# A ten-slot arena shared by attention and experts, tokens moved one lot ahead, and ten constant matmuls before each wait for a lot's weights

### What does this kernel compute?

```python
def rms_norm(x, g):
    xf = x.astype(jnp.float32)
    y = xf * lax.rsqrt(jnp.mean(xf * xf, axis=-1, keepdims=True) + RMS_EPS)
    return (y * g.astype(jnp.float32)).astype(x.dtype)
...
def hier_moe(u, w_group, b_group, w_router, b_router, w_gate, w_up, w_down):
    ...
    g_sel = jnp.argmax(glog, axis=-1)
    ...
    top_p, top_i = lax.top_k(jax.nn.softmax(elog_g, axis=-1), EXPERT_TOPK)
    top_p = top_p / jnp.sum(top_p, axis=-1, keepdims=True)
    expert_id = g_sel[:, None] * EXPERTS_PER_GROUP + top_i
    combine = jnp.sum(jax.nn.one_hot(expert_id, N_EXPERTS, dtype=jnp.float32)
                      * (g_gate * top_p)[..., None], axis=1)

    def chunk(args):
        xc, cc = args
        h = jax.nn.silu(jnp.einsum('nd,edf->nef', xc, w_gate)) * jnp.einsum('nd,edf->nef', xc, w_up)
        h = h * cc[..., None].astype(h.dtype)
        return jnp.einsum('nef,efd->nd', h, w_down)
    ...

def reference(x, norm_mix, ...):
    h = x                                  # (1, 256, 1024) float32
    for layer in range(DEPTH):             # 2 layers
        u = rms_norm(h, norm_mix[layer])
        if layer % 2 == 0:
            h = h + even_mixer(...)        # MLA heads and sliding-window heads
        else:
            h = h + odd_mixer(...)         # MoBA heads and stick-breaking heads
        u = rms_norm(h, norm_ffn[layer])
        h = h + hier_moe(u, ...)           # 32 experts of width 256, two for each token
    return rms_norm(h, norm_final)
```

### What does the change do?

SBUF now holds ten 2 MB slots in one arena. Five of them (5 to 9) are also the tensors of attention (`qk`, `v1`, `v2`, `bias`, `wts`, `pt`, the first layer's constants), and their first expert weights are issued when the last product of attention's heads has been read for. `RING_ORDER` gives the order in which a layer's 48 slot loads go round the ten slots. The tokens of the next lot are moved inside the current one: four products of 512 columns with the one-hot matrix as the stationary side, a copy to `xt` by VectorE and ScalarE, and eight transposes. The token weights are turned there too, into the other half of `wT`. Before the wait for the weights of every lot but the first, PE runs ten products of the identity with constants, 256 columns each, into bank 0, which the lot then overwrites. The loops over lots are written out.

```diff
--- before.py
+++ after.py
-BUILDS = LOTS + 1
-RING = 6
+ARENA = 10
+MIXER = 4
+FIRST = LOT + LOT // 2
+ITEMS = LOTS * FIRST
+RING_ORDER = (0, 1, 2, 9, 5, 6, 7, 8, 3, 4)
+IN_ODD = (3, 4, 0, 1, 2, 9)
+OUT = (3, 4)
+MORE = (0, 1, 2, 9, 3, 4)
...
+class Arena:
+    def __init__(self, nc, ctx):
+        self.t = ctx.enter_context(nc.sbuf_tensor("ring", [P, ARENA, SLOT_COLS], F32))
+        self.landed = [ctx.enter_context(nc.semaphore(f"slot{s}_landed")) for s in range(ARENA)]
+        self.freed = [ctx.enter_context(nc.semaphore(f"slot{s}_freed")) for s in range(ARENA)]
+        self.fills, self.bytes = [0] * ARENA, [0] * ARENA
+        self.at = {}
+    def plan(self, key, slot, transfers):
+        self.bytes[slot] += 16 * transfers
+        self.at[key] = (slot, self.fills[slot], self.bytes[slot])
+        self.fills[slot] += 1
+    def slot(self, key):
+        return self.t[:, self.at[key][0], :]
+    def room(self, sp, key):
+        s, before, _ = self.at[key]
+        if before:
+            sp.wait_ge(self.freed[s], before)
+    def load(self, ins, key):
+        ins.then_inc(self.landed[self.at[key][0]], 16)
+    def arrived(self, eng, key):
+        s, _, total = self.at[key]
+        eng.wait_ge(self.landed[s], total)
+    def done(self, ins, key):
+        ins.then_inc(self.freed[self.at[key][0]], 1)
+    def spent(self, eng, key):
+        s, before, _ = self.at[key]
+        eng.wait_ge(self.freed[s], before + 1)
...
+        qk = area(5, 0, [2 * HEADS, T])
+        qT, kT = qk[:, 0:HEADS, :], qk[:, HEADS:, :]
+        v1, v2 = area(6, 0, [TT, 512]), area(6, TT * 512, [TT, 512])
+        swq, swk = area(6, 2 * TT * 512, [4, T]), area(6, 2 * TT * 512 + 4 * T, [T])
+        cs = area(6, 2 * TT * 512 + 5 * T, [2, BLK])
+        bias, left = area(7, 0, [HEADS, BLK]), area(7, HEADS * BLK, [2, BLK])
+        msk = left[0:HEADS, :, :]
+        wts, pt = area(8, 0, [6, BLK]), area(8, 6 * BLK, [4, BLK])
+        first_layer = area(9, 0, [3 * T + BLK])
+        rows = area(9, 3 * T + BLK, [2, BLK])[0:HEADS, :, :]
+        hot = area(9, 3 * T + 3 * BLK, [BLK])[0:BUCKETS, :]
+        kv_weights = area(9, 3 * T + 4 * BLK, [1024])
+        gfinal = area(OUT[0], 0, [D])
...
+        xt = view(scratch, 0, [D])
+        rt = view(scratch, 0, [16, TT, EXPERTS])
+        xg = view(uT, 0, [KD, P])
+        ys = view(uT, D, [2, HALF])
+        part = view(uT, D, [2, HALF])
...
+        for i in range(3):
+            A.plan(("in", 0, i), i, 1)
+        for i in range(2):
+            A.plan(("out", 0, i), OUT[i], 1)
+        for l in range(DEPTH):
+            if l:
+                for i in range(6):
+                    A.plan(("in", 1, i), IN_ODD[i], 1)
+                for i in range(2):
+                    A.plan(("out", 1, i), OUT[i], 1)
+            for i in range(ITEMS):
+                A.plan(("expert", l, i), RING_ORDER[i % ARENA], 2)
+        A.plan("gfinal", OUT[0], 1)
...
+        class Main(Set):
+            def key(self, g, j):
+                return ("expert", self.l, g * FIRST + j)
+            def weights(self, g, j):
+                return A.slot(self.key(g, j))
+            def landed(self, pe, g, j, it):
+                A.arrived(pe, self.key(g, j))
+            def used(self, ins, g, j):
+                A.done(ins, self.key(g, j))
+            def up_done(self, act, g, it):
+                A.spent(act, self.key(g, LOT - 1))
+            def down_done(self, dve, g, it):
+                A.spent(dve, self.key(g, FIRST - 1))
...
-        def act_lot(act, q, it, it2, odd):
-            s, n = q.use(LOT - 1, odd, it, it2)
-            act.wait_ge(q.freed[s], q.free_base[s] + 1 + n)
+        def by_depth(hf):
+            return xt.rearrange("s (k d) -> s d k", k=KD)[:, HD * hf:HD * (hf + 1), :]
+        def act_tokens(act, q, it):
+            act.wait_ge(q.x_moved, it * 4 + 2)
+            nc.scalar.activation(by_depth(1), bank[3][:, :].rearrange("s (d k) -> s d k", k=KD),
+                                 ACT.Copy).then_inc(q.xt1_ready, 1)
+        def act_lot(act, q, g, it):
+            q.up_done(act, g, it)
             nc.scalar.activation(sil, bank[0][:, 0:FE], ACT.Silu).then_inc(q.silu_ready, 1)
+            if g + 1 < LOTS:
+                act_tokens(act, q, it + 1)
             act.wait_ge(q.y_done, it + 1)
             nc.scalar.activation(ys[:, 0, :], bank[4][:, :], ACT.Copy).then_inc(q.y0_ready, 1)
...
+        def dve_tokens(dve, V, q, it):
+            dve.wait_ge(q.x_moved, it * 4 + 1)
+            V.tensor_copy(by_depth(0), bank[2][:, :].rearrange("s (d k) -> s d k", k=KD)).then_inc(q.xt0_ready, 1)
+        def dve_turned(dve, V, q, g, it):
+            gain = par[:, PAR[f"gffn{q.l}"][0]:PAR[f"gffn{q.l}"][1]]
+            dve.wait_ge(q.w_turned, it + 1)
+            V.tensor_copy(wT[:, g % 2, :], bank[1][:, T:2 * T]).then_inc(q.w_ready, 1)
             for hf in range(2):
+                dve.wait_ge(q.x_moved, it * 4 + (hf + 3))
                 ks = slice(4 * hf, 4 * hf + 4)
+                V.tensor_tensor(xg[:, ks, :], bank[2 + hf][:, :].rearrange("p (k s) -> p k s", k=4),
                                 gain[:, ks].unsqueeze(2).broadcast_to([P, 4, P]), ALU.mult).then_inc(q.x_ready, 1)
+        def dve_lots(dve, V, q, it0):
+            dve_tokens(dve, V, q, it0)
+            dve_turned(dve, V, q, 0, it0)
+            pick(dve, V, q, it0 + 1)
+            for g in range(LOTS):
+                it = it0 + g
+                dve.wait_ge(q.silu_ready, it + 1)
+                V.tensor_tensor(hs, sil, bank[0][:, FE:2 * FE], ALU.mult).then_inc(q.hs_ready, 1)
+                if g + 1 < LOTS:
+                    dve_tokens(dve, V, q, it + 1)
+                dve.wait_ge(q.hs_turned, it + 1)
+                V.tensor_copy(hT[:, :, :], bank[1][:, 0:2 * P].rearrange("p (j s) -> p j s", j=2))\
+                 .then_inc(q.h_ready, 1)
+                if g + 1 < LOTS:
+                    dve_turned(dve, V, q, g + 1, it + 1)
+                if g + 2 < LOTS:
+                    pick(dve, V, q, it + 2)
+                q.down_done(dve, g, it)
+                V.tensor_copy(ys[:, 1, :], bank[5][:, :]).then_inc(q.y1_ready, 1)
+                for hf in range(2):
+                    for tt in range(TT):
+                        dve.wait_ge(q.combined, it * 4 + (2 * hf + tt + 1))
+                        dst = h[:, tt, hf * HALF:(hf + 1) * HALF]
+                        V.tensor_tensor(dst, dst, bank[6 + tt][:, :], ALU.add).then_inc(q.added, 1)
+        def keep_warm(n, o):
+            for _ in range(n):
+                nc.tensor.matmul(o[:, 0:T], ident, con[:, 0:T], start=True, stop=True)
+        def mm_(o, lhsT, rhs, start, stop, **kw):
+            return nc.tensor.matmul(o, lhsT, rhs, start=start, stop=stop, **kw)
...
+        def pe_tokens(pe, q, it):
+            pe.wait_ge(q.sel_built, it + 1)
             for hf in range(2):
                 for tt in range(TT):
+                    ins = mm_(bank[2 + hf][:, :], sel[:, tt, :], u[:, tt, hf * HALF:(hf + 1) * HALF],
+                              tt == 0, tt == TT - 1)
+                ins.then_inc(q.x_moved, 1)
+            pe.wait_ge(q.wsel_built, it + 1)
+            for tt in range(TT):
+                for i in range(2):
+                    ins = mm_(bank[1][:, T + tt * P:T + (tt + 1) * P], wsel[:, 2 * tt + i, :], ident, i == 0, i == 1)
+            ins.then_inc(q.w_turned, 1)
+        def pe_turn_tokens(pe, q, it):
+            pe.wait_ge(q.xt0_ready, it + 1)
+            pe.wait_ge(q.xt1_ready, it + 1)
             for hf in range(2):
                 for k in range(4):
+                    ins = nc.tensor.transpose(bank[2 + hf][:, k * P:(k + 1) * P],
+                                              xt[:, (4 * hf + k) * P:(4 * hf + k + 1) * P], ident)
+                ins.then_inc(q.x_moved, 1)
+        def pe_lots(pe, q, it0):
+            pe_tokens(pe, q, it0)
+            pe_turn_tokens(pe, q, it0)
+            for g in range(LOTS):
+                it = it0 + g
+                ws = []
+                if g:
+                    keep_warm(10, bank[0])
                 for e in range(LOT):
+                    q.landed(pe, g, e, it)
+                    ws.append(q.weights(g, e).rearrange("p (w k f) -> p k w f", w=2, k=KD))
+                for k in range(KD):
+                    if k % 4 == 0:
+                        pe.wait_ge(q.x_ready, it * 2 + (k // 4 + 1))
                     for e in range(LOT):
                         ce = e * SLOTS
+                        ins = mm_(bank[0][ce:ce + SLOTS, :].rearrange("p (w f) -> p w f", w=2),
+                                  xg[:, k, ce:ce + SLOTS], ws[e][:, k], k == 0, k == KD - 1)
+                        if k == KD - 1:
+                            q.used(ins, g, e)
+                if g + 1 < LOTS:
+                    pe_tokens(pe, q, it + 1)
+                pe.wait_ge(q.hs_ready, it + 1)
+                for j in range(2):
```

(157 more changed lines are left out.)

231 lines of the change are left out of this document (65 added, 166 removed).

### What did one profiled run look like?

The page is one execution under the profiler, slowest core; times in us unless marked ns, Lnnn a source line. Parts: engine busy times, 40 slices in busy tenths (PEclk is TensorE's granted clock), DMA queues, the critical chain, the costliest instruction groups (busy, mean ns, idle before and its releaser), DMA issues.

```text
span 797.1 us, 9259 instructions
## 1 busy us (share of the span) xinstructions
PE 677.4 (85%) x3532; PEld 402.9 (51%) x3532; DVE 251.2 (32%) x759; ACT 112.3 (14%) x266; POOL 10.8 (1%) x12
## 2 busy tenths in 40 slices
PE   6997896898898898895899976988898898889884
PEld 4885445453454353351777744547265255255251
DVE  2328516223223223224100048226223223222224
ACT  2027403001001001002000046112000000000001
POOL 1020000000000000000000000000000000000000
PEclk9999999898999898999899998998899898998897
DMA  9995222299999999999843442032599999999981
GB/s 364 420 371 223 107 105 106 102 417 422 417 414 422 416 415 422 416 415 429 324 170 147 136 180 92 16 111 101 213 416 404 420 415 419 419 416 419 418 360 55
DMA packets 41039, 240.19 MB, mean 301 GB/s; under 512 B 3776, under 2 KB 3968, under 8 KB 22704
## 3 DMA queue, kind: packets, MB, share of 16 engines
q1 hardware_dynamic: 39152, 233.09, 72.3%
q0 software_dynamic: 1600, 6.32, 2.1%
q10 hardware_dynamic: 256, 0.37, 0.1%
HBM read 238.69 MB, written 4.22 MB: 305 GB/s over the span
## 4 chain that ended last, share of the span: by engine, by line
PE 80%; DVE 13%; issue 3%; ACT 2%; DMA 1%; DVEq 0%; SPq 0%; ACTq 0%
PE bank L555 50%; PE bank L1081 26%; DVE v L516 2%; PE bank L1097 2%; PE bank L590 1%; DVE wts L988 1%; DVE v L507 1%; DVE v L511 1%; DVE hT L538 1%; DVE bias L536 1%; DVE u L900 1%; DVE cs L1006 1%; DMA h<-in_x 1%; ACT u L773 1%; ACT wts L826 0%
## 5 line engine op out<-in xcount | busy, mean ns | idle before, releaser
L555 PEld LDWEIGHTS bank<-v,u 128*128 128x128 f32 x512 | 124.2, 334 | 6.8 <-issue 3.3
L555 PE MATMUL bank<-v,u 128*128 128x128 f32 x512 | 122.9, 400 | 0.7 <-DVE v L511 0.7
L555 PE MATMUL bank<-ring,bias 128*32 128x512 f32 x896 | 113.1, 594 | 0.0
L555 PE MATMUL bank<-ring,hT 128*32 128x512 f32 x512 | 89.1, 859 | 9.8 <-DVE hT L538 9.8
L1081 PE MATMUL bank<-uT,ring 128*128 128x256 f32 x400 | 88.6, 384 | 0.0
L1081 PEld LDWEIGHTS bank<-uT,ring 128*128 128x128 f32 x400 | 77.0, 193 | 11.4 <-issue 0.7
L555 PE MATMUL bank<-bias,v 128*128 128x512 f32 x128 | 62.2, 618 | 0.0
L555 PE MATMUL bank<-qk,bias 128*32 128x512 f32 x128 | 56.4, 594 | 0.9 <-DVE bias L530 0.9
L555 PEld LDWEIGHTS bank<-ring,hT 128*32 128x32 f32 x512 | 21.1, 151 | 68.6 <-issue 61.7
L1081 PE MATMUL bank<-ring,u 128*128 128x512 f32 x128 | 55.5, 594 | 0.0
L590 PE MATMUL bank<-con,bias 128*128 128x128 f32 x32 | 9.7, 399 | 51.9 <-DVE bias L536 51.9
(11 more groups left out here) (145 smaller groups left out, 544.9 us busy)
## 6 DMA issues: line engine op xcount, KB each, us to landing
ring<-in_down SPq DMA_DIRECT2D x64, 1024.0 KB, 15.1
ring<-in_gate SPq DMA_DIRECT2D x56, 1024.0 KB, 12.3
ring<-in_up SPq DMA_DIRECT2D x56, 1024.0 KB, 14.4
ring<-in_stream SPq DMA_DIRECT2D x12, 2048.0 KB, 20.4
qk<-in_gate SPq DMA_DIRECT2D x8, 1024.0 KB, 19.5
qk<-in_up SPq DMA_DIRECT2D x8, 1024.0 KB, 17.9
bias_rows<-short_rows POOLq DMA_DIRECT2D x2, 1536.0 KB, 27.7
ring<-in_stream SPq DMA_DIRECT2D x2, 1024.0 KB, 8.5
```

Source lines behind the costliest of these rows:

```text
L555: return nc.tensor.matmul(o, lhsT, rhs, start=start, stop=stop, **kw)
```

### What were the times without the change?

| what | value |
|---|---|
| time, median of 3 | 798.14 us |
| time of the profiled execution | 798.96 us |
| its span | 797.1 us |
| PE busy | 677.4 us (85%) |
| DVE busy | 251.2 us (32%) |
| moved by DMA | 240.19 MB, mean 301 GB/s |
| chain that ended last | PE 80% (L555 alone 50%), DVE 13%, issue 3% |
| issue of the first refill after each lot's gate and up products, layer 0 | 152.91, 181.65, 211.69, 241.46, 270.22, 299.88, 330.25 us |
| of PE's waits in the span, those for L590's operand | 51.9 us in 16 |

### What did the forecast say?

PE's lot was taken as the later limit, 27.4 us (about 27.6 with waits) against the transfers' 26.9. From 29.6, seven lots in each of two layers gain 2.0 us each, 28 us: 770 us, 8 times in 10 between 757 and 785.

### Faster or slower?

Run time went down by 3.9%.

The changed kernel takes 767.41 us (median of 4 runs, 767.12 to 769.43), the kernel before 798.88 us in the same comparison: ratio 0.961, 95% interval 0.9586 to 0.9634. The profiled executions have spans of 765.1 and 797.1 us, 32.0 us apart.

What follows compares the result with a forecast made beforehand.

Steps and rivals of the forecast that it cites:

- three of its steps: Expert stages: PE sets the pace at about 27.6 us a lot, token work fills PE's waits, the last lot's tail hardly changes.
- both limits: Expert stages: PE's work at some 30.3 us a lot and saturated transfers at 30.2 us lie close; the change acts on both.
- Which limit sets the pace: Expert stages after the change: PE is the later limit, about 27.6 us a lot with small leftover waits.
- PE's lot at 27.4 us: PE in an expert lot: 23.0 us of work plus 4.4 us for ten constant products, against a pace of 29.6 before.
- the transfers' 26.9: Expert weight loads: 36 slots of 5.04 us plus 7.07 us is 188.5 us for seven lots, 26.9 each.
- The eight extra transposes: PE in an expert lot: eight more transposes cost 2.8 us.
- the products for the tokens, the token weights and the transposed product: PE in an expert lot: tokens 3.9 us, token weights 1.16 us, transposes 0.7 us.
- Two terms of their sum: Transfers' limit for seven lots: 36 slots at 5.04 us each, and the last lot's gate and up products at 7.07 us.
- 28 us forecast: Expert stages: seven lots of each layer gain 2.0 us each, 28 us in two layers.
- the waits are filled with the next lot's token work: PE's 3.24 and 0.52 us waits for the gated product are filled, so the clock should stay up.
- the down products ran slow because of the wait: Down products after PE's waits take 6.33 us where 3.5 should do; with the waits filled, the clock should stay up.
- The tail of the last lot: End of each layer's expert stage, after the last lot's gate and up products: hardly changes.

### Why was the prediction right on the time and wrong on three of its steps?

**The time.** 770 us was forecast, 767.4 measured. The main cause is that ten slots and a shorter lot of PE came together. In the kernel before, PE needed 29.5 to 29.7 us a lot on average, with no wait for weights, and with seven slots the transfers cannot go faster either: with the shorter lot in seven slots, where they set the pace, a lot took 29.8 us. So neither could gain without the other. The runs show all four combinations, with the time of seven lots in layer 0 and layer 1 in brackets:

| | lot of before | shorter lot |
|---|---|---|
| seven slots | 798.9 us (206.7, 207.6) | 798.0 us (208.3, 208.3) |
| ten slots | 797.2 us (206.3, 206.0) | 767.4 us (193.6, 194.4) |

(The kernel before measured 798.9 to 800.7 us beside these runs. The ten-slot kernel with the lot of before has no constant products, which alone change nothing, and like the seven-slot kernel with the shorter lot it carries the written-out loops and the shorter last lot of the changed one; the brackets hold neither.) That the change acts on both limits, as forecast, is thereby shown.

**Which limit sets the pace: wrong.** The forecast put PE's lot at 27.4 us, above the transfers' 26.9, and so expected PE to set the pace, at 27.6. PE's lot is 24.7 us in the first lots. The eight extra transposes had been taken at 2.8 us from a pair that ran at the lower clock (0.69 us at a granted 0.50); they take 1.06 us. The rest of the difference is that the parts overlap a little and that the products for the tokens, the token weights and the transposed product took 3.70, 1.05 and 0.38 us where 3.9, 1.16 and 0.7 were assumed. The transfers set the end. Two terms of their sum were too small: the last lot's weights landed 184.8 us after the first lot's products, 5.13 us for each of 36 slots against 5.04 assumed, and the last lot's products took 8.77 us instead of 7.07, at a granted clock of 0.80 after a wait of 3.75 us. That makes 27.7 us a lot on average. So the gain of 13.1 and 13.2 us in the two layers came out near the 28 us forecast by luck: PE's lot as forecast and the transfers' as measured happen to be the same. Without the constant products PE's early lots fall to 20.4 us and the kernel takes 766.9 us, the same, so PE's lot is not what sets the end.

**Why the lot became shorter: wrong.** The forecast was that the waits are filled with the next lot's token work. With the token work put back behind the combination, and no constant products, the kernel takes 767.7 us and a lot 22.8 us. The long wait had come from VectorE's order: it built the next lot's one-hot matrices, 2.35 us, ahead of the product that PE waited for. The change moved that call too, behind the copy of the transposed product, and the forecast did not count it. In ten slots with the lot of before, moving this one call takes an early lot from about 29.5 to 24.9 us and the kernel from 797.2 to 770.3 us. The rest of the way, to 22.8 us with the other gather and to 20.4 us with the overlap, is hidden by the transfers. That the down products ran slow because of the wait was right: 6.37 us at a granted clock of 0.55 after waits of 3.25 and 0.52 us, 3.64 us at 1.00 after 0.84 and 0.52.

**The rest of the kernel: two effects missed.** The tail of the last lot was to stay, and lost 5.0 and 4.7 us, because the same wait and slow down products stood in it: the kernel before builds matrices for a next lot there as well, the changed one does not. Against that, VectorE's stretch between the experts' last addition and its next instruction, which holds the branch over the code for later rounds, became longer: from 1.03 to 6.24 us in layer 0 and from 0.72 to 2.82 us in layer 1, a net loss of 3.4 and 2.1 us against before. With that code left out the kernel takes 758.6 us. The two misses, 9.8 us gained and 5.5 lost, cancel in part, which is luck as well.

**The clock.** Granted is 1.00 of 2.4 GHz from 200 to 240 us, where PE waits for nothing, and 0.95 from 244 to 346 us, where each lot begins with a wait of 2.6 to 5.3 us for weights. Even with ten constant products ahead of the wait, the gate and up products took 8.4 to 9.7 us instead of 7.07 after six of the eight waits of the two layers; after one of 5.34 us they ran at 0.50 for their first microsecond, the lower of the two levels. After the two others, of 2.62 and 3.69 us, they took 7.07 us. The Trainium skill, "TensorE: Matmul & The Clock Gate", section "HAM oscillation — how this bites in real kernels", describes a kernel whose products restart at the half clock after each wait for a transfer. The trace agrees after six waits of eight. It cost the end little here, 1.7 and 2.7 us in the last lots of the two layers, since the transfers go on while the other lots' products run slower.

**The transfers' rate.** 415 to 419 GB/s were moved through the lots of both kernels. The Trainium skill, "DMA: Bandwidth & Descriptors", section "Where 436 GB/s comes from", puts the ceiling of the ports at 435 GB/s. The trace stays 4 per cent under it, so by that figure, as an estimate, a higher rate could shorten the expert stage by no more than that; the rest would have to come from loading earlier or loading less.

### What carries over to other kernels?

Two limits within a few per cent of each other (here 29.5 us a lot for PE, 29.8 for the transfers) hide one another: before changing one, work out from the rows what the other allows, and expect little from either change alone. A trace without a single wait for a transfer can still be close to the transfers' limit; the busy share and the rate in the window (here 1.02 and 416 GB/s) give the hint. An engine that is a third busy, as VectorE was here, can set the pace by the order of its instructions: look at what stands directly ahead of the one that is waited for.

### What did the runs show that was not expected?

- Moving one helper's call on VectorE, 2.35 us of work, was worth 27.0 us once the slots were ten (797.24 to 770.29 us), since each lot but a layer's last lost 2.4 us of wait and the lower clock that followed it, until the transfers set the pace: seven lots went from 206.3 and 206.0 us to 193.8 and 194.0.
- The stretch in which VectorE branches over code that does not run took 6.24 us while the transfers ran (406 GB/s) and 2.82 us at the end of the kernel, where almost none did (3 GB/s); in the kernel before, whose code there has loops, it took 1.03 and 0.72 us. The kernel without that code took 8.3 us less than the one without the constant products on the same chip. Whether the written-out loops or another part of the change made the stretch longer, and why it is longer in the first place than in the second, was not tried.
